# The first expert block's gather, turn, loads and roundings placed in the routing stage, two lower parts on VectorE, and two changes at the ends of the expert stages

**Profiler page.** One profiled execution on the slowest core, in us unless ns is written; L12 is line 12 of the kernel. 1 busy time (PEld: TensorE's weight loads), 2 busy tenths in 40 slices (PEclk: granted clock), 3 DMA queues, 4 the chain that ended last, 5 costly groups with the idle time before them and its releaser, 6 DMA issues. The chain is left out here.

```text
span 3136.2 us, 38071 instructions
## 1 busy us (share of the span) xinstructions
PE 2863.1 (91%) x14048; PEld 2291.7 (73%) x14048; DVE 2072.7 (66%) x2001; ACT 1561.3 (50%) x1746; POOL 492.2 (16%) x488
## 2 busy tenths in 40 slices
PE   7998999999989799999997799999989479999993
PEld 5883566788868588888876678877778368888883
DVE  6997454323347588888875733327765668888885
ACT  4112565522221377877864521125663167777773
POOL 0005300000000111111112312019443000000001
PEclk9998999999999799999998899998999789999996
DMA  7103413642336557995125411100005679999995
GB/s 267 53 27 94 121 62 103 186 154 97 138 124 213 208 223 300 417 365 214 54 101 174 135 68 47 54 8 28 1 21 190 228 280 409 394 401 398 396 385 198
DMA packets 144711, 575.12 MB, mean 183 GB/s; under 512 B 18536, under 2 KB 41856, under 8 KB 104640
## 3 DMA queue, kind: packets, MB, share of 16 engines
q1 hardware_dynamic: 116560, 485.99, 41.0%
q0 software_dynamic: 15840, 57.68, 5.7%
q10 hardware_dynamic: 12176, 29.63, 2.7%
HBM read 584.92 MB, written 82.69 MB: 213 GB/s over the span
## 5 line engine op out<-in xcount | busy, mean ns | idle before, releaser
L1987 DVE TENSOR_TENSOR upper_split<-arena,upper_split 128x2048 fp32r<-128x2048 f32 x186 | 415.2, 2285 | 67.6 <-ACT upper_split L1931 67.6
L3345 DVE TENSOR_TENSOR upper_split_experts<-arena,upper_split_experts 128x2048 fp32r<-128x2048 f32 x144 | 328.8, 2291 | 46.3 <-ACT upper_split_experts L3299 44.6
L1931 ACT ACTIVATE upper_split<-arena 128x2048 fp32r<-128x2048 f32 x186 | 342.8, 1916 | 10.5 <-PEq L1598 5.7
L3299 ACT ACTIVATE upper_split_experts<-arena 128x2048 fp32r<-128x2048 f32 x144 | 275.4, 1917 | 95.4 <-PE banks L177 95.3
L175 PE MATMUL banks<-upper_split_experts 128*128 128x512 f32 x768 | 305.4, 398 | 13.2 <-DVE upper_split_experts L3345 13.2
L175 PE MATMUL banks<-upper_split 128*128 128x512 f32 x744 | 296.9, 399 | 8.8 <-DVE upper_split L1987 5.8
L177 PE MATMUL banks<-upper_split_experts 128*128 128x512 f32 x768 | 302.1, 393 | 0.0
L176 PE MATMUL banks<-upper_split_experts 128*128 128x512 f32 x768 | 302.0, 393 | 0.0
L177 PE MATMUL banks<-upper_split 128*128 128x512 f32 x744 | 291.7, 392 | 0.0
L176 PE MATMUL banks<-upper_split 128*128 128x512 f32 x744 | 291.5, 392 | 0.0
L175 PEld LDWEIGHTS banks<-upper_split_experts 128*128 128x128 f32 x768 | 146.2, 190 | 43.6 <-issue 14.0
(11 more groups left out here) (470 smaller groups left out, 6153.6 us busy)
## 6 DMA issues: line engine op xcount, KB each, us to landing
arena<-in_exp_up_k SPq DMA_DIRECT2D x124, 1024.0 KB
arena<-in_gate_up SPq DMA_DIRECT2D x96, 1024.0 KB, 8.7
arena<-in_exp_down_k SPq DMA_DIRECT2D x62, 1024.0 KB
arena<-in_down SPq DMA_DIRECT2D x48, 1024.0 KB, 7.7
upper_middle<-in_gate_up SPq DMA_DIRECT2D x32, 1024.0 KB, 8.6
upper_middle<-in_down SPq DMA_DIRECT2D x16, 1024.0 KB, 7.4
y<-arena POOLq DMA_DIRECT2D x31, 512.0 KB, 3.0
arena<-in_merge_w SPq DMA_DIRECT2D x8, 1536.0 KB, 10.7
```

Of the source, the lines that this page charges most:

```text
L1931: a.activation(rounded(high[s]), raw[s], ACT.Copy).then_inc(high_made[up], 1)
L1987: v.tensor_tensor(rounded(low[s]), raw[s], plain(high[s]), ALU.subtract).then_inc(low_made[up], 1)
L3299: a.activation(rounded(high[n % RING]), raw[n % RAW], ACT.Copy).then_inc(high_made, 1)
L3345: v.tensor_tensor(rounded(low[n % RING]), raw[n % RAW], plain(high[n % RING]), ALU.subtract).then_inc(low_made, 1)
```

**Old kernel.**

| what | value |
|---|---|
| median of three runs | 3134.54 us |
| profiled execution, own time | 3137.89 us |
| profiled execution, span | 3136.2 us |
| TensorE matmul busy | 2863.1 us (91%) |
| VectorE busy | 2072.7 us (66%) |
| ScalarE busy | 1561.3 us (50%) |
| GpSimd busy | 492.2 us (16%) |
| granted TensorE clock, mean | 0.954 |

**Computes.**

```python
def moe_ffn(h, w_router, router_bias, w_up, w_down):
    aff = sigmoid(xt @ w_router)              # 16 experts, best group of 4, top 2 of it
    ...                                       # order the tokens by expert, padded to blocks of 128
    blk_e = minimum(searchsorted(pad_end, arange(n_blocks) * 128, side='right'), 15)
    xs = concatenate([xt, zeros])[slot_tok].reshape(n_blocks, 128, D)
    def expert_block(args):
        xb, e = args
        gate, up = split(xb @ w_up[e], 2)     # 1024 -> 2 x 512
        return (silu(gate) * up) @ w_down[e]  # 512 -> 1024
    ...

e = (p[i] @ ple_proj[i]) * sigmoid(h @ ple_gate[i])

def ec_moe(x_tok, w_router, w_gate, w_up, w_down):   # second block: each expert takes 128 tokens
    xs = x_tok[idx]
    hg, hu = xs @ w_gate, xs @ w_up                  # 1024 -> 1024 each
    y = ((silu(hg) * hu) @ w_down) * g
    ...                                              # scatter-add
```

**Change tried.** In `output_and_norm` the two low parts of the PLE operands go from GpSimd to VectorE, behind the modulation sums. In `route`, the gather for the first expert block follows the token list at once; all four up slabs of that block are loaded there instead of two; TensorE makes the modulation group ahead of the last two PLE products and turns the gathered rows between these; ScalarE and VectorE split the first slab and the turned rows, and ScalarE rounds the second slab. Buffers are placed so that these tiles live through both stages (the turned PLE operands get a ring of four), and `grouped_experts` starts with its up product. In its last step, the first down slab is split ahead of the activations. In `chosen_experts`, each slab is split and waited for in two halves, and the last expert's first three down slabs are split ahead of its activations. The wait for the PLE stores goes from the end of `route` to SyncE in `grouped_experts`.

```diff
 output_and_norm
-            for i, (raw_part, high, low) in enumerate(ple):      # GpSimd
-                g.wait_ge(ple_high, i + 1)
-                g.tensor_tensor(rounded(low), raw_part, plain(high), ALU.subtract).then_inc(ple_low, 1)
-            g.wait_ge(ple_low, len(ple))
...
+            for i, (raw_part, high, low) in enumerate(ple):      # VectorE, after mod_row
+                v.wait_ge(ple_high, i + 1)
+                v.tensor_tensor(rounded(low), raw_part, plain(high), ALU.subtract).then_inc(ple_low, 1)
 route
+        @block.gpsimd
+        def _(g):
+            g.wait_ge(copied, 1)
+            g.indirect_dma_start(x, None, m["h1_rows"], bass.IndirectOffsetOnAxis(
+                ap=m["slot_token"][:, 0:1], axis=0)).then_inc(m["x_gathered"], 16)
...
-            c.step(v.tensor_copy(m["slot_token"], ps[:, 2, 0:NBLK]))
+            v.tensor_copy(m["slot_token"], ps[:, 2, 0:NBLK]).then_inc(copied, 1)
...
+            v.wait_ge(high_made, 1)
+            v.tensor_tensor(rounded(low[0]), slabs[0], plain(high[0]), ALU.subtract).then_inc(low_made, 1)
+            v.wait_ge(x_high, 1)
+            v.tensor_tensor(rounded(fl(xT[1])), flat2(ps, 2), plain(fl(xT[0])), ALU.subtract).then_inc(x_low, 1)
...
-            for n in range(6, NT):
-                ple(n)
             pe.wait_ge(w_loaded, 16 * 4)
             modulation_group(pe, core, 6, m["both"], w, QUARTER).then_inc(done, 1)
+            ple(6)
+            pe.wait_ge(m["x_gathered"], 16)
+            for k in range(ND):
+                t = pe.transpose(ps[:, 2 + k // 4, (k % 4) * P:(k % 4 + 1) * P],
+                                 x[:, k * P:(k + 1) * P], core.col("ident"))
+            t.then_inc(x_turned, 1)
+            ple(7)
...
                 if n + 1 < NT:
                     move_p(n + 1)
+                else:
+                    split(0)
+                    a.wait_ge(x_turned, 1)
+                    a.activation(rounded(fl(xT[0])), flat2(ps, 2), ACT.Copy).then_inc(x_high, 1)
+                    split(1)
...
-            for i, q in enumerate(ple_stored):
-                a.wait_ge(q, 16 * len(range(i, NT, len(rows))))
...
-            for q in range(2):
+            for q in range(4):
                 core.waited(sp)
                 sp.dma_start(m["first_slabs"][q], core.ins["exp_up_k"][bass.ds(e, 1), :, q * 2 * D:(q + 1) * 2 * D]
 grouped_experts
-            load(0, True, 2)
...
-            g.indirect_dma_start(x, None, m["h1_rows"], bass.IndirectOffsetOnAxis(
-                ap=m["slot_token"][:, 0:1], axis=0)).then_inc(gathered, 16)
...
-            turn_x(0)
             up(0)
...
-            split(0, 0)
-            split(0, 1)
-            move_x(0)
             for s in range(2, NU):
                 split(0, s)
...
+                if not more:
+                    split(j, NU)
                 move_h(j)
...
-                for s in range(NU, NS):
+                for s in range(NU if more else NU + 1, NS):
                     split(j, s)
 chosen_experts
                     for c in range(4):
+                        pe.wait_ge(low_made, 2 * n + c // 2 + 1)
...
-                    a.activation(rounded(high[n % RING]), raw[n % RAW], ACT.Copy).then_inc(high_made, 1)
+                    for c in range(2):
+                        half = slice(c * D, (c + 1) * D)
+                        a.activation(rounded(high[n % RING][:, half]), raw[n % RAW][:, half], ACT.Copy).then_inc(high_made, 1)
...
+            split("down", last, range(NDN - 1))
+            weigh(last - 1)
             move_h(last)
-            weigh(last - 1)
-            split("down", last, range(NDN))
+            split("down", last, range(NDN - 1, NDN))
             weigh(last)
...
-                    v.wait_ge(high_made, n + 1)
-                    v.tensor_tensor(rounded(low[n % RING]), raw[n % RAW], plain(high[n % RING]),
-                                    ALU.subtract).then_inc(low_made, 1)
+                    for c in range(2):
+                        half = slice(c * D, (c + 1) * D)
+                        v.wait_ge(high_made, 2 * n + c + 1)
+                        v.tensor_tensor(rounded(low[n % RING][:, half]), raw[n % RAW][:, half],
+                                        plain(high[n % RING][:, half]), ALU.subtract).then_inc(low_made, 1)
...
+            split("down", last, range(NDN - 1))
             move_h(last)
-            split("down", last, range(NDN))
+            split("down", last, range(NDN - 1, NDN))
```

More of the change, by code:

```diff
@@ L1571, in route @@
     pT, rows = m["pT"], m["ple_ring"]
-    ple_stored = [sem(f"ple_stored{i}") for i in range(len(rows))]
-    at = m["free"]
+    ple_stored = m["ple_stored"]
+    high_made, low_made, x_turned, x_high, x_low = (m["e1"][n] for n in ("high_up", "low_up", "x_turned", "x_high", "x_low"))
+    copied = sem("copied")
+    holes = list(m["free"])
+    at, end = holes.pop(0)
     def take(*shape):
-        nonlocal at
+        nonlocal at, end
         n = int(np.prod(shape))
+        while at + n > end:
+            at, end = holes.pop(0)
         at += n
@@ L1597, in route @@
     quads = lambda t: fl(t).rearrange("p (q e) -> p q e", e=EPG)
+    slabs, high, low, x, xT = m["first_slabs"], m["e1_high"], m["e1_low"], m["first_x"], m["e1_x"]
     with nc.Block() as block:
+        @block.gpsimd
[3 more added lines that the diff above has]
+                ap=m["slot_token"][:, 0:1], axis=0)).then_inc(m["x_gathered"], 16)
         @block.vector
         def _(v):
+            v.sem_inc(low_made, len(slabs))
             c = Chain(v, steps)
@@ L1686, in turn_p @@
                     pe.wait_ge(p_moved, n)
-                for x, part in enumerate((ph, pl)):
+                for i, part in enumerate((ph, pl)):
                     for k in range(2):
-                        t = pe.transpose(ps[:, 7, (2 * x + k) * P:(2 * x + k + 1) * P],
+                        t = pe.transpose(ps[:, 7, (2 * i + k) * P:(2 * i + k + 1) * P],
                                          plain(part[:, (2 * n + k) * P:(2 * n + k + 1) * P]), core.col("ident"))
@@ L1701, in ple @@
                         here = slice(k * D + half * HALF, k * D + (half + 1) * HALF)
-                        t = three_passes(pe, ps[:, 4 + half, :], (pT[:, n, k, :], pT[:, n, 2 + k, :]),
+                        t = three_passes(pe, ps[:, 4 + half, :], (pT[:, n % 4, k, :], pT[:, n % 4, 2 + k, :]),
                                          (wph[:, here], wpl[:, here]), k == 0, k == 1)
@@ L1717, in _ @@
                 pe.wait_ge(marked, 2 * i + 2)
-                for x in range(i * NT, (i + 1) * NT):
-                    t = pe.matmul(ps[:, 2, 0:NBLK], in_row[:, x, :], in_block[:, x, :],
-                                  start=(x == 0), stop=(x == 2 * NT - 1))
+                for q in range(i * NT, (i + 1) * NT):
+                    t = pe.matmul(ps[:, 2, 0:NBLK], in_row[:, q, :], in_block[:, q, :],
+                                  start=(q == 0), stop=(q == 2 * NT - 1))
             t.then_inc(listed, 1)
-            for n in range(6, NT):
-                ple(n)
             pe.wait_ge(w_loaded, 16 * 4)
             modulation_group(pe, core, 6, m["both"], w, QUARTER).then_inc(done, 1)
+            ple(6)
[5 more added lines that the diff above has]
+            ple(7)
         @block.scalar
@@ L1730, in move_p, with split @@
                 a.wait_ge(p_turned, n + 1)
-                a.activation(rounded(pT[:, n].rearrange("p a b -> p (a b)")), ps[:, 7, :], ACT.Copy).then_inc(p_moved, 1)
+                if n >= 4:
+                    a.wait_ge(product_made, 2 * (n - 4) + 2)
+                a.activation(rounded(pT[:, n % 4].rearrange("p a b -> p (a b)")), ps[:, 7, :], ACT.Copy).then_inc(p_moved, 1)
+            def split(s):
+                a.wait_ge(m["slab_loaded"][s], 16)
+                a.activation(rounded(high[s]), slabs[s], ACT.Copy).then_inc(high_made, 1)
             a.activation(fl(aff), m["logits"], ACT.Sigmoid).then_inc(sig, 1)
@@ L1779, in grouped_experts @@
     loaded, gathered = m["slab_loaded"], m["x_gathered"]
-    high_made = {True: sem("high_up"), False: sem("high_down")}
-    low_made = {True: sem("low_up"), False: sem("low_down")}
+    made = m["e1"]
+    high_made = {True: made["high_up"], False: sem("high_down")}
+    low_made = {True: made["low_up"], False: sem("low_down")}
     used = {True: sem("up_used"), False: sem("down_used")}
[L1783 to L1786, removed]
+    x_turned, x_high, x_low = made["x_turned"], made["x_high"], made["x_low"]
+    (picked, silu_done, h_ready, h_turned, h_high, h_low, y_taken) = map(sem, (
+         "picked", "silu_done", "h_ready", "h_turned", "h_high", "h_low", "y_taken"))
     y_stored = m["y_stored"]
@@ L1799, in grouped_experts @@
     idx = take(1, dt=I32)
[L1800 to L1803, removed]
+    high, low, xT, hT = m["e1_high"], m["e1_low"], m["e1_x"], m["e1_h"]
     plan = m["plan"]
@@ L1814, in _, with load @@
         def _(sp):
-            def load(j, up, skip=0):
```

(39 more changed lines are left out.)

**Estimate beforehand.** The prediction took TensorE to bound the kernel, idle or at lower clock in four places. Its terms, 9.5 + 4 + 4.5 + 0.6 + 1 = 19.6 us, less 2, gave 3117 us, 3109 to 3125 us 8 times in 10.

**Outcome.** Faster: a run takes 0.82% less time than it did.

The changed kernel takes 3108.98 us (median of four runs, 3108.36 to 3111.86); the kernel before took 3134.64 us beside it. The ratio is 0.9918, 95% interval 0.9906 to 0.993: 25.7 us faster, 8 us more than forecast and just outside the low end of the range. The profiled execution after took 3111.86 us with a span of 3110.2 us.

The account below looks back on a forecast made before the run.

Parts of the forecast that it names:

- The border: Between routing and expert blocks: early gather starts the first up product 8 to 10 us sooner, slab rounded; 9.5 us gained.
- The 2 us taken off: At the early gather in routing: it competes with four 1 MB slabs instead of two; 2 us deducted from the gain.
- The end of the chosen experts: Last expert's down product: three slabs split ahead leave about 3 us wait; 3 us saved plus 1.5 of clock.
- The halves in the chosen experts: Chosen experts' slab roundings: halving costs VectorE little and shortens the first chain; 1 us gained.
- The grouped end: End of grouped experts: first down slab split early takes VectorE's lower part off TensorE's 5.8 us wait; 3 us plus 1 clock.
- the PLE lower parts: Ahead of routing: moved from GpSimd to VectorE, about 2.29 us each, they end near 1039 instead of 1039.79; 0.6 us.
- The slower way that was named: Slab splitting: two handshakes cost 0.2 us on each of 192 slabs' path, 38 us, about 3155 us; slower: 0.02.

**Why the kernel got faster, and by more than forecast.**

**The main cause.** TensorE bounds this kernel (its products are busy for 91% of the span before), and the change fills or shortens places where it waited and then ran at half clock. The largest is the border between routing and the first expert block. With the first block's work put behind routing again, and the rest as after, the kernel gained 15.5 us instead of 23.3 to 25.7 us over the kernel before, TensorE again waited 8.2 us for the gather, and the first products ran at a clock of 0.59. The new order at the end of the grouped experts brings 4.5 us by the traces (19.60 to 15.09 us; no run took it back alone, but all seven executions that have it took 14.6 to 15.1 us). The new order at the end of the chosen experts brings 6.3 us (29.89 us with the old order, 23.56 us with the new order alone). Splitting the chosen experts' slabs in halves brings 2.7 us more.

**The border: mechanism right, size within its spread.** The forecast counted 9.5 us for a routing block that ends within 2 us of before and a first up product that starts 8 to 10 us sooner, and took off 2 us because the gather would compete with four slab loads instead of two. Counted from routing's sigmoid, TensorE's last routing work ended 0.4 us sooner in one execution after and 2.2 us later in the other, and the first up product started 10.7 and 7.9 us sooner. Up to the first Silu it took 67.70 us before, and 54.87 and 59.34 us after: 12.8 or 8.4 us where 7.5 were forecast net. The 4.5 us between these two go with the clock: the same program ran the stretch behind the token list at 1.00 in one execution and at 0.53 in the other. Two kernels that differ from it in the chosen experts alone show the same pair, 54.95 us at 1.00 and 59.35 us at half clock. The execution of before had half clock there as well (0.50), so 8.4 us is the gain at equal clock.

The 2 us taken off are not borne out. With two slabs loaded early instead of four, TensorE waited 1.4 us for the gather inside routing and the gather took 10.84 us from its issue to ScalarE's first copy of the turned rows; with four, in the four traces that have them beside an early gather, the wait was 1.0 to 2.5 us and the gather took 9.88 to 11.02 us. At equal clock the 9.5 us were too much by 1.1 us, and the 2 us covered for it, so that the net came near the measured gain is in part luck.

What the forecast did not name is that the slab loads are a chain of their own beside the gather, and that the later of the two decides. With two slabs loaded early instead of four, the gather still early, TensorE waited 4.0 us for the third slab, and the stretch took 64.91 us. With four slabs early and the gather late, TensorE waited 10.9 us for the gather, and it took 66.23 us. Only both together bring the 8 to 13 us. The wait for the PLE stores, which the change moved too, has no run of its own; with the gather late it stood moved, and the border was no shorter.

**The end of the chosen experts: the most clearly mis-sized term.** With three slabs split ahead of the last activations, the forecast left a wait of about 3 us and counted 3 us saved and 1.5 us of clock, 4.5 in all; the stretch became 6.7 us shorter. The wait fell by 3.8 us (6.3 to 2.5 us), and the clock brought 2.9 us (6.7 less 3.8), since after the short gap it stayed at 1.00, where after the long one the first 6.70 us of the product ran at 0.54. With whole slabs the same order left the same 2.5 us, so the order did it, not the halves.

The Trainium skill, "TensorE: Matmul & The Clock Gate", Part 1, says that the default state of the array is throttled and that activity releases the throttle. By that rule a shorter wait pays twice; the traces agree, with 1.00 after a wait of 2.5 us and 0.54 after 6.3 us.

**The halves in the chosen experts: too small.** The forecast gave them 1 us. With whole slabs put back, the stretch from the first turn's copy to the second Silu took 60.70 us against 57.99 us: 2.7 us. Most of it is wait: TensorE's first product waits 3.6 us with halves and 5.3 us without, and the wait at the second expert (0.7 us with whole slabs) is gone. The execution of before took 62.95 us there, but its further 2.3 us belong to a longer stretch at 0.50 and not to the slabs, which are whole in both. Later the halves bring nothing and cost nothing: 34.46 us an expert in both, although a slab's lower part takes 2.36 us in two halves and 2.29 us whole, because TensorE is the longer pole (busy all of the 10.00 us from 3053 to 3063 us in the kernel before).

The Trainium skill, "VectorE: DVE Perf Modes", in its section on the trn2 errata, says that each VectorE instruction that reads from SBUF pays a fixed extra latency, so that many small tiles pay it often. The trace agrees with the direction and shows 0.07 us a slab here (2.36 less 2.29), which this stage hides.

**The grouped end and the PLE lower parts: near.** For the first down slab split ahead of the last block's activations 4 us were forecast and 4.5 measured; TensorE's wait there fell from 5.8 to 1.8 us. For the PLE lower parts on VectorE instead of GpSimd 0.6 us were forecast and 0.8 measured (10.07 to 9.24 us from the modulation sums to routing).

**The slower way that was named** (0.2 us more per slab by two handshakes, 38 us) did not occur: fourteen experts take 482.40 us before and after.

In sum, the forecast was a gain of 17.6 us, and no place that it counted came out slower. The step that failed is the sizing of two terms: too little by 2.2 us for the last down product (4.5 forecast, 6.7 measured, of which 0.8 is wait and 1.4 is clock), and by 1.7 us for the halves (1 against 2.7, mostly wait). The border's net was 0.9 us too little at equal clock (7.5 against 8.4) and 5.3 where the clock stayed up (12.8), and its 2 us for the competition of the loads stand for nothing that the runs show. At equal clock the measured terms add up to 23.1 us (8.4, 4.5, 6.7, 2.7 and 0.8), near the 23.3 us that the change gained when it was run a second time. The first comparison showed 25.7 us, and its four executions had a higher mean granted clock (0.959 to 0.963) than the four of the second (0.957 to 0.958). What sets the clock around the token list, half in some executions of the same code and full in others, stays open, and with it the 2.4 us between the two comparisons.

**What to carry to other kernels.**

Count a wait of the bounding engine with the half-clock stretch behind it: at the end of the chosen experts 3.8 us less wait brought 2.9 us of clock. Compare single executions at equal clock: of 12.8 us at the border, 4.5 went with the clock of the one execution. Where a stage starts from nothing, list every chain that the first product needs and move them all; one of two chains moved alone brought little here (from routing's sigmoid to the first Silu 66.23 and 64.91 us, against 54.87 to 59.34 with both and 67.70 with neither). Splitting a rounding in two pays at the start of such a chain, 2.7 us in the chosen experts, and not in the steady state (34.46 us an expert either way).

**What was not expected of the hardware.**

The same routing code ran at two levels of the granted clock in different executions: 1.00 in one execution behind the token list and 0.53 in another of the same program, 4.5 us apart up to the first Silu (54.87 and 59.34 us). And a gather with slab loads issued right beside it took longer. From its issue to ScalarE's first copy of the turned rows it was 6.55 us in the kernel before (1086.46 to 1093.01), where the next loads came 1.3 us behind it; 8.37 us at the start of the grouped experts with four early loads (1083.76 to 1092.13); and 9.88 us inside routing after the change, beside the four loads (1070.94 to 1080.82). The number of loads made no difference that shows: with two of them beside the gather it took 10.84 us (1072.67 to 1083.51). Under TensorE's other work the longer gathers were the cheaper ones: TensorE waited 2.4 us for that of 9.88 us, and 8.0 us for that of 6.55 us.
